# Halved x tiles, key weights in two more pieces and a new order of the stages in a retention block

## Chip, cores and metric

One Trainium2 chip, all 8 cores, one launch. Each core computes 128 of the 1024 tokens. Time is device time in microseconds (us) of the slowest core; the profile is of one execution.

## What is computed

One block over x (1024 tokens, 1024 channels), float32:

```python
h = rms_norm(x, norm_in)
a_in, a_gate, q, k, v, r_gate, g_a, g_b = split(h @ w_in)
ya = pool_mixer(a_in, w_pool, pool_scale) * silu(a_gate)    # windows 2, 4, 8, 16
ya = ya @ w_a
yb = retention(rotary(q), rotary(k), v) * silu(r_gate)      # 4 heads, chunks of 64
yb = yb @ w_b
merged = sigmoid(g_a) * ya + sigmoid(g_b) * yb
out = rms_norm(x + merged @ w_o, norm_out)
```

## The kernel before

**Work and numbers.** Every large product is a sum of three matmuls of float32r halves (`mm3`, L477 to L479): hi*hi, hi*lo, lo*hi. So each operand is split after it lands: ScalarE (ACT) writes the high part (L740, a copy), VectorE (DVE) the low part (L962 for weights, L965 for x and others that carry a gain). Every core computes the keys of all 1024 tokens (so it splits all of x) and queries, gates and outputs of its own 128. The keys of a head are made in PSUM banks `pair[half]`, 512 tokens in each half, from 8 channel tiles k of x. DVE turns them into rotated keys (`rope_keys`, L995) and frees the bank. `scores` multiplies them with the queries, `take_scores` scales and decays the result into `s_f`, `split_s` splits that (`s_hi`, `s_lo`), and `sum_x` and `values` then give the retention output as (scores * x) * v weights. `o_norm` takes squares on ACT (L872), a power on GpSimd (L940) and four products on DVE (L1179), on which the next transposes of TensorE (PE) wait.

**Stream.** Weights come as 512 KB entries (128 x 1024 float32) from `in_wstream` into `w_raw`, five slots deep (`RAW`). A "unit" is such an entry of a block: in a projection it feeds six 512-column matmuls. Units are split into a ring of five (`RING`), and from `FIRST_WIDE`, which is the unit of `sum_x` 1, into a ring of ten that uses room freed by the keys. SyncE (SP) issues the loads in order (`load`, L417) and waits until the split of the entry five places before is done.

**Order.** `STEPS` is written out by hand. PE walks through it as it stands. `split_order` (L182) makes from it `WORK`, the order of ACT, DVE and GpSimd: ahead of each block it puts the units up to that block's last and some more, as many as the last `("ahead", n)` says. SP's loads follow `WORK` too. All engines are in order, so a unit that has not landed also holds back what stands behind it on ACT.

**Start.** `FIRST_PIECES` gives the order in which the first entries are loaded and split: for k = 0 to 3 a piece of the first head's key weights (128 x 256) and the two 512-token halves of tile k of x, then the rest of the key weights in one piece (128 x 1024), then tiles 4 to 7 whole (128 x 1024). `FIRST_KEYS` is the order in which `first_keys` uses them: tiles 0 to 3 with both halves each, then the first halves of tiles 4 to 7, then their second halves. It waits on counts of `x_lo_s` and `wk_lo_s`. Behind the first pieces stand in `WORK`: `("wk", 1, 0)`, `("own", 0)`, `("rope", 0, 0)`, `("trig", 0)`, `("trig", 1)`, `("wk", 1, 1)`.

Of the kernel before, what the change touches and what calls it, by code (L numbers as in the profile page):

```python
# [104 lines left out]
FIRST_PIECES = tuple(piece for k in range(4) for piece in (("wk", k), ("x", 2 * k), ("x", 2 * k + 1))) + (("wk", 4),) + \  # L105
    tuple(("x", n) for n in range(8, len(X_PIECES)))
# [12 lines left out]
    ("stat", 8), ("stat", 9), ("rope", 0, 1), ("keys", 1, 1, 0), block("q", 0), ("ahead", 3), ("q_rope", 0),
    ("stat", 3), ("keys", 1, 0, 1), ("trig", 2), ("spread", 0), ("q_turn", 0), block("q", 1), ("scores", 0),  # L120
    ("q_rope", 1), ("rope", 1, 0), ("ahead", 3), ("stat", 1), block("a_in", 0), ("pool_rows", 0), ("ahead", 2),
    ("keys", 1, 1, 1), ("stat", 0), ("scores", 1), ("stat", 4), block("a_in", 1), ("pool", 0), ("pool_rows", 1),
    ("wk", 2, 0), ("wk", 2, 1), ("rope", 1, 1), block("a_in", 2), ("keys", 2, 0, 0), ("keys", 2, 1, 0), ("stat", 6),
    ("stat", 7), ("pool", 1), ("pool_rows", 2), block("a_in", 3), ("stat", 2), ("pool", 2), ("pool_rows", 3),
    ("stat", 5), ("take", 0), ("take", 1), ("keys", 2, 0, 1), block("a_gate", 0), ("ahead", 5), ("scores", 2),
    ("take", 2), ("scores", 3), ("wk", 3, 0), block("mix", 0), ("rope", 2, 0), ("wk", 3, 1), ("keys", 2, 1, 1),
    ("q_turn", 1), block("a_gate", 1), ("keys", 3, 0, 0), ("pool", 3), block("g_a", 0), ("take", 3), ("rope", 2, 1),
    ("keys", 3, 1, 0), block("mix", 1), block("g_a", 1), ("ya_turn", 0), ("keys", 3, 0, 1), ("scores", 4),
    ("rope", 3, 0), block("w_a", 0), block("w_a", 1), ("scores", 5), ("take", 4), ("take", 5), ("keys", 3, 1, 1),
# [1212 lines left out]
```

## Time and profile before

| what | value |
|---|---|
| time, median of 3 runs | 337.41 us (317.2 to 337.77) |
| the profiled execution | 318.1 us |
| its span (slowest core, 0) | 316.2 us |
| spans of the 8 cores | 311.4 to 316.2 us |
| PE busy | 299.9 us, 95% |
| DVE busy | 242.4 us, 77% |
| ACT busy | 185.0 us, 58% |
| read from HBM on the core | 77.62 MB |

The profiled execution's own time, 318.1 us, is the span of its slowest core and 1.9 us around it. Busy times are sums over the span.

### The profile page before, as it was taken

How to read it: one execution, taken by the hardware profiler on the slowest of the kernel's cores; microseconds unless marked ns; L12 is line 12 of the kernel's file. 1: busy time of each engine (PE TensorE's matmuls, PEld its weight loads, DVE VectorE, ACT ScalarE, POOL GpSimd, SP SyncE). 2: the span in 40 equal slices, each digit the busy share in tenths (PEclk: the TensorE clock that was granted, in tenths of full speed). 3: DMA queues.
4: the chain of work that ended last, by engine and by line, in shares of the span. 5: the costliest groups of instructions: out<-in, count | busy, mean ns of one | idle time of the engine just before them, and what ended most of it. 6: DMA issues, size and time to landing. Idle time of an engine off the chain costs nothing.

```text
span 316.2 us, 4946 instructions; the slowest of 8 cores (311.4 to 316.2 us)
## 1 busy us (share of the span) xinstructions
PE 299.9 (95%) x1504; PEld 253.6 (80%) x1504; DVE 242.4 (77%) x299; ACT 185.0 (58%) x255; POOL 11.7 (4%) x29
## 2 busy tenths in 40 slices
PE   6799999999999999999999998999999997999892
PEld 6677788799989898888888887888888885888671
DVE  0668877688887768989687899777777878958593
ACT  2675556725543667365453788675665769655352
POOL 1000010000003000000000000000000004000001
PEclk9799999999999999999999999999999997999998
DMA  5999799885949697578818987998999997899721
GB/s 128 306 325 300 224 268 301 279 245 176 311 144 294 214 280 253 150 257 274 251 55 254 319 288 259 289 293 282 286 278 293 301 309 241 236 283 304 241 68 66
DMA packets 23289, 78.47 MB, mean 248 GB/s; under 512 B 2720, under 2 KB 3616, under 8 KB 23264
## 3 DMA queue, kind: packets, MB, share of 16 engines
q1 hardware_dynamic: 22656, 76.61, 78.9%
q0 software_dynamic: 320, 1.31, 1.1%
q8 instruction: 13, 0.21, 0.3%
q10 hardware_dynamic: 288, 0.24, 0.2%
q14 instruction: 12, 0.10, 0.1%
HBM read 77.62 MB, written 0.52 MB: 247 GB/s over the span
## 4 chain that ended last, share of the span: by engine, by line
PE 78%; DMA 8%; DVE 4%; issue 3%; SPq 3%; ACT 2%; POOL 0%; POOLq 0%; DVEq 0%; ACTq 0%
PE pair L477 10%; PE proj L477 10%; PE proj L478 10%; PE proj L479 10%; PE pair L479 9%; PE pair L478 9%; PE turn L654 4%; DMA x_raw<-in_x_turned 4%; PE proj L558 4%; PE turn L479 3%; PE turn L478 3%; PE turn L477 3%; DMA w_raw<-in_wstream 2%; DMA trig_q<-in_trig_q 2%; PE turn L638 2%
## 5 line engine op out<-in xcount | busy, mean ns | idle before, releaser
L740 ACT ACTIVATE ring_hi<-w_raw 128x1024 fp32r<-128x1024 f32 x81 | 84.9, 1059 | 62.7 <-DMA w_raw<-in_wstream 38.5
L962 DVE TENSOR_TENSOR ring_lo<-w_raw,ring_hi 128x1024 fp32r<-128x1024 f32 x81 | 96.3, 1221 | 23.8 <-ACT ring_hi L740 22.4
L477 PE MATMUL pair<-x_hl,wk_hi 128*128 128x512 f32 x128 | 51.2, 400 | 3.8 <-DVE x_hl L965 3.8
L478 PE MATMUL pair<-x_hl,wk_hi 128*128 128x512 f32 x128 | 50.4, 394 | 0.0
L479 PE MATMUL pair<-x_hl,wk_lo 128*128 128x512 f32 x128 | 50.4, 394 | 0.0
L477 PE MATMUL proj<-ring_hi,own_hl 128*128 128x512 f32 x82 | 33.2, 405 | 0.0
L478 PE MATMUL proj<-ring_lo,own_hl 128*128 128x512 f32 x82 | 32.8, 400 | 0.0
L479 PE MATMUL proj<-ring_hi,own_hl 128*128 128x512 f32 x82 | 32.6, 397 | 0.0
L477 PEld LDWEIGHTS pair<-x_hl,wk_hi 128*128 128x128 f32 x128 | 24.4, 191 | 10.1 <-issue 5.3
L479 PEld LDWEIGHTS pair<-x_hl,wk_lo 128*128 128x128 f32 x128 | 24.3, 190 | 5.2
L478 PEld LDWEIGHTS pair<-x_hl,wk_hi 128*128 128x128 f32 x128 | 24.5, 191 | 4.8
L962 DVE TENSOR_TENSOR far_lo<-w_raw,far_hi 128x1024 fp32r<-128x1024 f32 x19 | 22.8, 1221 | 4.6 <-ACT far_hi L740 4.5
L740 ACT ACTIVATE far_hi<-w_raw 128x1024 fp32r<-128x1024 f32 x19 | 19.7, 1056 | 6.8 <-DMA w_raw<-in_wstream 6.1
L962 DVE TENSOR_TENSOR wide_lo<-w_raw,wide_hi 128x1024 fp32r<-128x1024 f32 x14 | 17.0, 1223 | 3.4 <-ACT wide_hi L740 3.1
L740 ACT ACTIVATE wk_hi<-w_raw 128x1024 fp32r<-128x1024 f32 (+1 forms) x11 | 9.1, 825 | 16.4 <-PE pair L479 8.6
L477 PEld LDWEIGHTS proj<-ring_hi,own_hl 128*128 128x128 f32 x82 | 15.9, 193 | 3.5
L479 PEld LDWEIGHTS proj<-ring_hi,own_hl 128*128 128x128 f32 x82 | 15.7, 191 | 3.7
L478 PEld LDWEIGHTS proj<-ring_lo,own_hl 128*128 128x128 f32 x82 | 15.7, 191 | 3.3
L740 ACT ACTIVATE wide_hi<-w_raw 128x1024 fp32r<-128x1024 f32 x14 | 14.7, 1059 | 5.3 <-DMA w_raw<-in_wstream 5.0
L962 DVE TENSOR_TENSOR wk_lo<-w_raw,wk_hi 128x1024 fp32r<-128x1024 f32 (+1 forms) x11 | 10.2, 932 | 10.0 <-ACT wk_hi L740 9.8
L558 PE MATMUL proj<-own_hl,ring_hi 128*128 128x264 f32 (+3 forms) x64 | 16.6, 345 | 0.0
L965 DVE SCALAR_TENSOR_TENSOR x_hl<-x_raw,gain,x_hl 128x512 fp32r<-128x512 f32 (+1 forms) x12 | 10.9, 928 | 7.3 <-ACT x_hl L740 7.3
(197 smaller groups left out, 562.7 us busy)
## 6 DMA issues: line engine op xcount, KB each, us to landing
w_raw<-in_wstream SPq DMA_DIRECT2D x113, 512.0 KB, 6.4
w_raw<-in_x_rows SPq DMA_DIRECT2D x9, 512.0 KB, 7.4
w_raw<-in_x_cols SPq DMA_DIRECT2D x8, 512.0 KB, 6.6
x_raw<-in_x_turned SPq DMA_DIRECT2D x8, 256.0 KB, 8.0
x_raw<-in_x_turned SPq DMA_DIRECT2D x4, 512.0 KB, 12.3
decay<-in_decays POOLq DMA_DIRECT2D x4, 320.0 KB, 7.6
trig_k<-in_trig_k SPq DMA_DIRECT2D x2, 512.0 KB, 17.4
w_raw<-in_own_turned SPq DMA_DIRECT2D x2, 376.0 KB, 15.6
```

Of the source, the lines that this page charges most:

```text
L477: nc.tensor.matmul(dst, a_hi, b_hi, start=first, stop=False)
L478: nc.tensor.matmul(dst, a_hi, b_lo, start=False, stop=False)
L479: return nc.tensor.matmul(dst, a_lo, b_hi, start=False, stop=last)
L558: nc.tensor.matmul(both, wh[:, cols], own_hl[:, :, k, 0:rows], start=k == 0, stop=False)
L638: mm = nc.tensor.transpose(bank[:, c * P:(c + 1) * P], src(c), ident)
L654: mm = nc.tensor.matmul(bank[:, cols], keys[:, j, s * TOK:(s + 1) * TOK], q_t[:, 2 * h + j, queries], start=j == 0, stop=j == 1)
L740: return nc.scalar.activation(dst, src, ACT.Copy, scale=scale)
L962: return nc.vector.tensor_tensor(dst, src, hi.bitcast(F32), ALU.subtract)
L965: return nc.vector.scalar_tensor_tensor(out=dst, in0=src, scalar=scale, in1=hi.bitcast(F32), op0=ALU.mult, op1=ALU.subtract)
```

## The change

The x tiles 4 to 7 are loaded and split in halves of 512 tokens: the first halves of all four, then the second halves. The second part of the key weights becomes two pieces of 512 columns, the second of them behind the halves of tiles 4 and 5. `first_keys` waits for each piece of x. `STEPS` has a new order; the changes that the text speaks of: `("rope", 0, 0)` and `("trig", 0)` stand ahead of `("wk", 1, 0)`; `scores` 1 follows `scores` 0 directly; `mix` 0 stands ahead of `scores` 2; `split_s` 0 stands ahead of the units of `r_gate` 1; `sum_x` 1 stands behind all four `r_gate` blocks, so the ring of ten begins at unit 59 and no longer at unit 51, and unit 51 is split behind `split_s` 3; the last look-ahead is 7 and no longer 8, so that one unit less is split ahead of `o_norm`.

```diff
-WK_PIECES = tuple((0, k * DK, (k + 1) * DK) for k in range(4)) + ((1, 0, UNIT),)
+WK_PIECES = tuple((0, k * DK, (k + 1) * DK) for k in range(4)) + ((1, 0, 2 * DK), (1, 2 * DK, UNIT))
 X_PIECES = tuple((k, half * HALF, (half + 1) * HALF) for k in range(4) for half in range(2)) + \
-    tuple((k, 0, SEQ) for k in range(4, KT))
+    tuple((k, half * HALF, (half + 1) * HALF) for half in range(2) for k in range(4, KT))
-FIRST_PIECES = tuple(piece for k in range(4) for piece in (("wk", k), ("x", 2 * k), ("x", 2 * k + 1))) + (("wk", 4),) + \
-    tuple(("x", n) for n in range(8, len(X_PIECES)))
+FIRST_PIECES = tuple(piece for k in range(4) for piece in (("wk", k), ("x", 2 * k), ("x", 2 * k + 1))) + \
+    (("wk", 4), ("x", 8), ("x", 9), ("wk", 5)) + tuple(("x", n) for n in range(10, len(X_PIECES)))
 STEPS = [
-    ("wk", 1, 0), ("own", 0), ("rope", 0, 0), ("trig", 0), ("trig", 1), ("wk", 1, 1), ("keys", 1, 0, 0), ("own", 1),
+    ("rope", 0, 0), ("trig", 0), ("wk", 1, 0), ("own", 0), ("wk", 1, 1), ("trig", 1), ("keys", 1, 0, 0), ("own", 1),
...
-    ("rope", 3, 1), block("r_gate", 0), ("ahead", 6), ("split_s", 0), ("scores", 6), ("take", 6), ("scores", 7),
-    ("take", 7), ("late", 0), ("split_s", 1), ("split_s", 2), ("split_s", 3), ("late", 1), block("r_gate", 1),
-    block("sum_x", 0), block("sum_x", 1), block("values", 0), block("values", 1), block("sum_x", 2),
-    block("r_gate", 2), block("r_gate", 3), block("g_b", 0, 0, 2), block("sum_x", 3), block("values", 2),
-    block("sum_x", 4), ("ahead", 4), ("ahead", 2), ("ahead", 8), block("values", 3), block("sum_x", 5),
+    ("take", 5), ("keys", 3, 1, 1), ("rope", 3, 1), ("ahead", 5), ("split_s", 0), block("r_gate", 0), ("scores", 6),
+    ("take", 6), ("scores", 7), ("take", 7), ("late", 0), ("split_s", 1), ("split_s", 2), ("split_s", 3),
+    ("late", 1), block("r_gate", 1), block("sum_x", 0), block("r_gate", 2), block("r_gate", 3), block("sum_x", 1),
+    block("values", 0), block("sum_x", 2), block("values", 1), block("sum_x", 3), block("values", 2),
+    block("sum_x", 4), block("values", 3), ("ahead", 2), ("ahead", 7), block("sum_x", 5), block("g_b", 0, 0, 2),
     block("values", 4), block("sum_x", 6), block("values", 5), block("sum_x", 7), block("values", 6),
-            engine.wait_ge(wk_lo_s, len(WK_PIECES) - 1 + part if h == 0 else wk_hi_split(h, part))
+            engine.wait_ge(wk_lo_s, (4, 6)[part] if h == 0 else wk_hi_split(h, part))
-                    if half == 0 and k < 5:
-                        pe.wait_ge(wk_lo_s, k + 1)
-                    if half == 0 or k < 4:
-                        pe.wait_ge(x_lo_s, 2 * k + half + 1 if k < 4 else k + 5)
+                    if half == 0 and k in (0, 1, 2, 3, 4, 6):
+                        pe.wait_ge(wk_lo_s, (0, 1, 2, 3, 4, 6).index(k) + 1)
+                    pe.wait_ge(x_lo_s, X_PIECES.index((k, half * HALF, (half + 1) * HALF)) + 1)
```

## Rows read from the trace of the kernel before

**Rows 1.** The page, part 1: busy us, share of the span, instructions

```profile
PE 299.9 (95%) x1504; PEld 253.6 (80%) x1504; DVE 242.4 (77%) x299; ACT 185.0 (58%) x255; POOL 11.7 (4%) x29
```

**Rows 2.** Cores: span and mean granted TensorE clock

```profile
core 0: 316.2 us, clock 0.984
core 1: 311.4 us, clock 0.997
...
core 6: 315.5 us, clock 0.996
```

**Rows 3.** Waits of PE, core 0: total us, times, longest

```profile
PE pair L477 <- DVE x_hl L965: 3.8, 3, 3.3
PE turn L638 <- DVE r_gate L1179: 2.1, 1, 2.1
...
PE turn L477 <- DVE s_lo L962: 0.8, 1, 0.8
```

**Rows 4.** Windows, core 0: busy us by engine; granted clock, DMA share, GB/s

```profile
10.00:36.00 26.00, 25.45 (x105) 20.18 (x105) 18.98 (x26) 14.79 (x21) 0.00 (x0) 0.95 0.99 304
60.00:190.00 130.00, 130.00 (x708) 112.49 (x707) 108.26 (x154) 72.03 (x111) 4.33 (x7) 1.00 0.77 235
190.00:200.00 10.00, 9.20 (x55) 8.07 (x54) 10.00 (x11) 7.92 (x9) 0.00 (x0) 1.00 0.81 255
200.00:260.00 60.00, 60.00 (x305) 51.11 (x305) 45.02 (x42) 39.47 (x42) 0.00 (x0) 1.00 0.94 293
260.00:275.00 15.00, 12.78 (x57) 10.21 (x56) 13.58 (x15) 12.72 (x23) 3.34 (x8) 0.89 0.74 243
```

**Rows 5.** Waits of PE on core 6: 10 to 26 us, then 180 to 270 us

```profile
PE pair L477 <- DVE x_hl L965: 3.9, 5, 1.4
...
PE turn L477 <- DVE s_lo L962: 1.2, 1, 1.2
PE turn L638 <- DVE r_gate L1179: 1.1, 1, 1.1
```

**Rows 6.** Timeline, core 0, PE in `first_keys`: start, us, instruction, idle before it

```profile
22.48 0.47 PE L477 MATMUL pair<-x_hl,wk_hi 128*128 128x512 f32 x1 [0.18 <-DVE x_hl L965]
...
24.48 0.48 PE L477 MATMUL pair<-x_hl,wk_hi 128*128 128x512 f32 x1 [0.37 <-DVE x_hl L965]
```

**Rows 7.** Lines by form: splits of x on DVE: busy us, mean ns

```profile
L965 DVE SCALAR_TENSOR_TENSOR x_hl<-x_raw,gain,x_hl 128x512 fp32r<-128x512 f32 x8 | 5.8, 750 | 6.3 <-ACT x_hl L740 6.3
L965 DVE SCALAR_TENSOR_TENSOR x_hl<-x_raw,gain,x_hl 128x1024 fp32r<-128x1024 f32 x4 | 5.1, 1284 | 1.1 <-ACT x_hl L740 1.0
```

**Rows 8.** Timeline, core 0, SP: four whole tiles of x issued

```profile
8.49 3.17 SPq L448 DMA_DIRECT2D x_raw<-in_x_turned  x4
```

**Rows 9.** Timeline, core 0, DVE: first and last of five instructions of `rope` 0 0

```profile
30.20 1.23 DVE L1005 TENSOR_TENSOR rope_tmp<-pair,trig_k 128x1024 f32<-128x1024 f32 x1 [0.33 <-DMA trig_k<-in_trig_k]
...
33.72 0.69 DVE L1014 TENSOR_TENSOR keys<-rope_tmp 128x512 f32<-128x512 f32 x1
```

**Rows 10.** Timeline, core 0, DVE ahead of `sum_x` 0: unit 51, then `split_s` 1 to 3

```profile
188.51 1.22 DVE L962 TENSOR_TENSOR wide_lo<-w_raw,wide_hi 128x1024 fp32r<-128x1024 f32 x1
189.65 0.35 DVE L1110 TENSOR_TENSOR s_f<-s_f,decay 128x192 f32<-128x192 f32 x1
189.92 2.29 DVE L962 TENSOR_TENSOR s_lo<-s_f,s_hi 128x640 fp32r<-128x640 f32 x3
```

**Rows 11.** Timeline, core 0, ACT: units 90 and 91, then the first square of `o_norm`

```profile
258.99 1.06 ACT L740 ACTIVATE ring_hi<-w_raw 128x1024 fp32r<-128x1024 f32 x1 [1.30 <-DMA w_raw<-in_wstream]
260.25 1.06 ACT L740 ACTIVATE wide_hi<-w_raw 128x1024 fp32r<-128x1024 f32 x1 [0.20 <-DMA w_raw<-in_wstream]
261.22 0.58 ACT L872 ACTIVATE o_junk<-pair 128x512 f32<-128x512 f32 x1
```

**Rows 12.** Chain of waits behind the stop at 264.67: start, us, what

```profile
266.52 0.43 PE proj L477
...
268.98 0.24 PE proj L477
```

More of the change, by code:

```diff
@@ L104 @@
     tuple((k, half) for half in range(2) for k in range(4, KT))
-FIRST_PIECES = tuple(piece for k in range(4) for piece in (("wk", k), ("x", 2 * k), ("x", 2 * k + 1))) + (("wk", 4),) + \
-    tuple(("x", n) for n in range(8, len(X_PIECES)))
+FIRST_PIECES = tuple(piece for k in range(4) for piece in (("wk", k), ("x", 2 * k), ("x", 2 * k + 1))) + \
+    (("wk", 4), ("x", 8), ("x", 9), ("wk", 5)) + tuple(("x", n) for n in range(10, len(X_PIECES)))
 STEPS = [
-    ("wk", 1, 0), ("own", 0), ("rope", 0, 0), ("trig", 0), ("trig", 1), ("wk", 1, 1), ("keys", 1, 0, 0), ("own", 1),
[L119 to L129, printed above, removed]
-    ("rope", 3, 1), block("r_gate", 0), ("ahead", 6), ("split_s", 0), ("scores", 6), ("take", 6), ("scores", 7),
-    ("take", 7), ("late", 0), ("split_s", 1), ("split_s", 2), ("split_s", 3), ("late", 1), block("r_gate", 1),
-    block("sum_x", 0), block("sum_x", 1), block("values", 0), block("values", 1), block("sum_x", 2),
-    block("r_gate", 2), block("r_gate", 3), block("g_b", 0, 0, 2), block("sum_x", 3), block("values", 2),
-    block("sum_x", 4), ("ahead", 4), ("ahead", 2), ("ahead", 8), block("values", 3), block("sum_x", 5),
@@ new lines @@
+    ("rope", 0, 0), ("trig", 0), ("wk", 1, 0), ("own", 0), ("wk", 1, 1), ("trig", 1), ("keys", 1, 0, 0), ("own", 1),
+    ("stat", 8), ("stat", 9), ("rope", 0, 1), ("ahead", 3), ("keys", 1, 1, 0), block("q", 0), ("q_rope", 0),
+    ("stat", 3), ("keys", 1, 0, 1), ("spread", 0), ("q_turn", 0), ("trig", 2), block("q", 1), ("q_rope", 1),
+    ("scores", 0), ("ahead", 3), ("scores", 1), block("a_in", 0), ("rope", 1, 0), ("ahead", 2), ("keys", 1, 1, 1),
+    ("pool_rows", 0), block("a_in", 1), ("pool", 0), ("stat", 1), ("pool_rows", 1), ("wk", 2, 0), ("pool", 1),
@@ new lines @@
+    ("wk", 2, 1), block("a_in", 2), ("keys", 2, 0, 0), ("keys", 2, 1, 0), ("stat", 0), ("stat", 6), ("rope", 1, 1),
+    ("stat", 7), ("pool_rows", 2), ("stat", 2), ("stat", 4), ("pool", 2), ("stat", 5), block("a_in", 3),
+    ("pool_rows", 3), ("take", 0), ("take", 1), ("keys", 2, 0, 1), block("a_gate", 0), block("mix", 0),
+    ("ahead", 1), ("scores", 2), ("ahead", 5), ("scores", 3), ("take", 2), ("take", 3), ("keys", 2, 1, 1),
+    ("wk", 3, 0), ("rope", 2, 0), ("wk", 3, 1), block("a_gate", 1), ("keys", 3, 0, 0), ("pool", 3), ("q_turn", 1),
@@ new lines @@
+    block("g_a", 0), ("keys", 3, 1, 0), ("rope", 2, 1), block("mix", 1), block("g_a", 1), ("ya_turn", 0),
+    ("keys", 3, 0, 1), ("scores", 4), ("rope", 3, 0), block("w_a", 0), block("w_a", 1), ("scores", 5), ("take", 4),
+    ("take", 5), ("keys", 3, 1, 1), ("rope", 3, 1), ("ahead", 5), ("split_s", 0), block("r_gate", 0), ("scores", 6),
+    ("take", 6), ("scores", 7), ("take", 7), ("late", 0), ("split_s", 1), ("split_s", 2), ("split_s", 3),
+    ("late", 1), block("r_gate", 1), block("sum_x", 0), block("r_gate", 2), block("r_gate", 3), block("sum_x", 1),
@@ L327, in build @@
         x_in = [sem(f"x_in{i}") for i in range(len(X_PIECES))]
-        first_wk_in, decay_in = [sem(f"first_wk_in{i}") for i in range(3)], sem("decay_in")
+        first_wk_in, decay_in = [sem(f"first_wk_in{i}") for i in range(5)], sem("decay_in")
         gains_in, trig_k_in, trig_k_in2, trig_q_in, consts_in, stored = (sem(n) for n in (
```

## The prediction

> **What bounds the kernel now.** First the page's busy times: PE works 299.9 of 316.2 us, DVE 242.4, ACT 185.0 [rows 1]. So TensorE is the bound and the question is only where it stands idle. Then the cores: the slowest takes 316.2 us, the fastest 311.4 us for the same work [rows 2]; the time is that of the unluckiest core, and a gain must be had on that one. Then the waits of PE on core 0 [rows 3]: 3.8 us for the splits of x, of which 3.3 us is one wait, 2.1 us for the gated rows of `o_norm`, 0.8 us for the last low half of the scores. The windows [rows 4] show the rest: from 60 to 190 us and from 200 to 260 us PE is never idle. There is a second thing in them. Between 200 and 260 us the DMA engines are 0.94 busy and move 293 GB/s; a unit of 512 KB (0.524 MB) then takes 0.524/0.293 = 1.79 us, while PE uses one up in a projection in six matmuls of 0.24 us [rows 12], 1.44 us. In this stretch the stream has little room, and a unit that is late also holds back ACT.
>
> The profiled execution took 318.1 us, its span 316.2 us and 1.9 us around it. It is 0.9 us above the lowest of the three runs shown and 19.3 us below their median; the same program took both times. The sum is made against 318.1 us and the forecast is for an execution of that kind.
>
> **The first keys.** The waits for x are 3.8 us in all on core 0, but the 3.3 us are ahead of the very first matmul, and the pieces up to tile 3 are loaded in the same order after the change. So this wait stays. What the change can take are the two stops of 0.18 and 0.37 us at tiles 4 to 7 [rows 6]: 0.55 us on core 0. Why they go: for the first halves of tiles 4 to 7 PE needs 4 x 6 x 0.24 = 5.8 us. Before, 512 KB of weights and four whole tiles, 2.62 MB, have to land over that time, 8.6 us at the 304 GB/s of that stretch [rows 4]; after, 512 KB and four halves, 1.57 MB, 5.2 us. Core 6 loses 3.9 us in the same stretch [rows 5]; most of that stands at tiles 0 to 3, whose loads the change leaves alone, and stays. Gain on core 0: 0.55 us; ends 0 (another stop in their place) and 0.55.
>
> What this costs: four more splits on each engine. Two halves take DVE 2 x 0.750 us against 1.284 us [rows 7], 0.22 us more for each tile, 0.86 us in all, beside PE; DVE is busy 18.98 of 26 us there [rows 4], so it is hidden. If it were not, 0.86 us would be the price. Five more DMAs leave SP (four of x, one of weights). Four issues took 3.17 us, 0.8 each [rows 8], so what SP issues behind them (trig_k, the second head's weights, own tokens) leaves up to 5 x 0.8 = 4.0 us later. It queues behind the x tiles in the DMA engines anyway, which are 0.99 busy, so I take 0, and keep 0 and 4.0 as ends. The DMA engines move 304 GB/s with eight halves and four whole tiles mixed [rows 4]; that row shows no loss from the halves.
>
> The Trainium skill speaks against the halves: its page "DMA: Bandwidth & Descriptors", section "Anatomy of one DMA — SWDGE (gpsimd) path", fits a DMA as 2.0 us plus its bytes over 436 GB/s, whatever its size. An estimate from that page for five more DMAs, if nothing of them overlaps, is 5 x 2.0 = 10 us, and the time would be some 326 us; the 0.99 busy share at 304 GB/s says that they overlap.
>
> **Rope first.** DVE now does `rope` 0 0 ahead of the low half of the second head's first weights and of `own` 0. In the trace `rope` 0 0 takes from 30.20 to 34.41, 4.2 us [rows 9], and starts behind the own tokens. After the change it starts when PE has both parts of half 0, that is 5.8 us before `first_keys` ends. 4.2 us later it is done, then comes the split of weights, 1.22 us [rows 10]: 5.4 us of 5.8. PE's next block needs both. So a stop of 0 to 0.3 us may come, I take 0.2 us as a cost. Queued behind the waiting rope on DVE are that split and `own` 0; nobody but PE's next keys waits for them. Core 0 has no stop at this place before, so nothing is won.
>
> **The order between 60 and 190 us.** `scores` 1 next to `scores` 0, `mix` 0 ahead of `scores` 2, `stat` later, `q_turn` 1 behind `keys` 3 0 0: the same instructions on every engine, 0 removed. PE is full for the 130 us and DVE has 22 us free there [rows 4]. I take 0; the ends are 0 and +2.1 us, the largest single stop that this trace has in the steady part [rows 3].
>
> **The scores' split.** Ahead of `sum_x` 0 DVE is busy for all of the ten us [rows 4], and PE stands 0.8 us on the last `s_lo` [rows 3]. In the row before stands unit 51, 1.14 us from its start to the next instruction, ahead of `split_s` 1 to 3 [rows 10]. After the change this unit is behind `split_s` 3. So the last `s_lo` is 1.14 us earlier against a stop of 0.80: the stop goes, gain 0.80 us. (`split_s` 0 ahead of the units only changes places with them.) On core 6 it is 1.1 of 1.2 us [rows 5]. The price: the slot of unit 51 in `w_raw` comes free later, so SP issues one load up to 2.5 us later, and `r_gate` 2 and 3 now run from the ring of five. What it could cost is a rival below.
>
> **o_norm.** ACT does units 90 and 91 ahead of the squares. Unit 90 landed so late that ACT was idle for 1.30 us, unit 91 for 0.20 us more, and the first square came at 261.22 [rows 11]. From it the rows follow through GpSimd and DVE to PE, which stood 2.1 us [rows 3]. With one unit less ahead the square can start at 258.99 + 1.06, 260.05: 1.17 us earlier. Gain: 1.17 us of the 2.1, if the stream is as far as before. Behind the stop PE ran on the lower of its two clock levels (1.2 GHz, matmuls of 0.43 us) for six matmuls before it was back at 0.24 us [rows 12], 6 x 0.19 = 1.1 us. If the stop falls away wholly, this goes too; I don't count it, as some 0.9 us of stop stay.
>
> **Do the gains add?** If the stream sets the time of `o_norm`, what PE gained before it (0.55 + 0.80) only makes the stop longer, and just 1.17 us is left. If it follows PE (its loads are released by DVE, which waits for PE), all add. Before 200 us it followed: DMA share 0.77 in the 130 us [rows 4]. I take all: 0.55 - 0.20 + 0.80 + 1.17 = 2.3 us. 318.1 - 2.3 = 315.8 us. A second limit: core 1 has no large stops left and takes 311.4 us, 4.8 us less; as the time is the maximum over eight cores, each with its own luck, the result can't go far below 313.
>
> **Rivals.** (1) The gains stop at the stream, or another core takes over: core 6 with 315.5 us, 0.7 us below core 0 [rows 2], has a stop of only 1.1 us at `o_norm`. Then 0.7 to 1.2 us are gained, 317.2 us. For it: the DMA share of 0.94; against: core 6 has more to gain at the start than core 0. (2) Everything passes on and the low clock level behind `o_norm` goes as well: 2.3 + 0.9 + 1.1 = 4.3 us, 313.8 us. For it: core 1 shows the same work in 311.4 us. Against: the stop has to close entirely. (3) Slower: `r_gate` 2 and 3 together with `r_gate` 1 are twelve units with only one `sum_x` between them, and up to unit 58 they have the ring of five, where the kernel before has the ring of ten from unit 51. Eight units at 1.79 us against 1.44 us of PE are 2.8 us short; with no lead PE stops for these and has its low clock once, 1.1 us, and the one load issued late adds up to 2.5 us. 2.8 + 1.1 + 2.5 - 2.3 = 4.1: 322.2 us. It decides if the stream has less than two units of lead at the beginning of `r_gate` 2; against it: `w_raw` holds five landed entries while DVE works on the scores, 5 x 1.44 us of PE. (4) The halves cost transfer or issue time after all: 4.0 us at the start less 0.80 and 1.17, 320.1 us. For it the 0.8 us for an issue [rows 8], against it the backlog in the engines. (5) The order in the middle leaves one stop of 2.1 us: 317.9 us.
>
> **Chances.** Forecast 0.47; (1) 0.22; (2) 0.14; (3) 0.08; (4) 0.03; (5) 0.06. Slower by over 2% (above 324.5 us) is the tail of (3) and (4), 0.05; faster by over 2% (below 311.7 us) the tail of (2), 0.06; 2% is about what a measurement of this kernel can tell from no change. The rest, 0.89, is within 2%. The range reaches from a little below (2) to between (4) and (5)'s ends, 312.8 to 320.3 us, and leaves out less than 2 in 10.
>
> **What would show it.** PE's waits for x at tiles 4 to 7 (after some 20 us) are gone on all cores, those ahead of them are still there; no more than 0.3 us ahead of `keys` 1 0 0; the wait for `s_lo` is under 0.2 us; the one for the `r_gate` rows has about 1 us less on the slow cores; PE is full from 60 to 190 and from 193 to 260 us. Wrong if PE waits for `ring_lo` in `r_gate` 2 or 3, if the slowest core has a new stop of 1 us or more anywhere, or if the wait in `o_norm` grows by what was won before it.

## The result, and the profile after

The changed kernel took 340.16 us (338.57 to 341.39, six executions), the kernel before, in turns with it on the same chip, 326.9 us (317.2 to 337.77, six). The ratio is 1.069, with an interval of 1.065 to 1.074: slower, where no change that can be measured was forecast. The profiled execution took 339.81 us, its span 337.9 us.

The first thing to read is not a wait. Cores of the changed kernel: span and mean granted TensorE clock.

```profile
core 0: 312.3 us, clock 0.990
core 1: 317.3 us, clock 0.981
core 2: 332.6 us, clock 0.906
core 3: 335.2 us, clock 0.907
core 4: 337.9 us, clock 0.889
core 5: 335.5 us, clock 0.897
core 6: 311.0 us, clock 0.992
core 7: 314.1 us, clock 0.985
```

Four cores took 311.0 to 317.3 us, about what all eight took before [rows 2]. The other four, in two neighbouring pairs, took some 20 us more at a mean clock of 0.89 to 0.91. One row of the page (the granted clock of core 4 in 40 slices, in tenths) shows it as a single stretch:

```profile
PEclk9598888888888888888888999999999999999789
```

Windows of core 4 (length; PE, PEld, DVE, ACT, POOL busy; granted clock, DMA share, GB/s):

```profile
18.00:22.50 4.50, 4.50 (x21) 3.72 (x21) 2.81 (x4) 2.72 (x5) 0.00 (x0) 1.00 0.98 276
...
22.00:182.00 160.00, 160.00 (x728) 138.70 (x727) 112.69 (x163) 75.84 (x113) 5.49 (x8) 0.81 0.70 218
182.00:310.00 128.00, 126.80 (x641) 107.55 (x641) 103.68 (x106) 87.28 (x113) 3.88 (x9) 1.00 0.88 272
```

PE is busy for all of the 160 us, at 0.81 of the full clock: this is not its level of 1.2 GHz and it did not stand idle ahead of it. 728 matmuls in 160 us are 4.55 per us; the full clock does 708 in 130 us [rows 4], 5.45 per us, and would need 133.7 us. So the stretch costs 26 us. In each of the six executions two or three pairs of cores had a mean clock of 0.89 to 0.91. The kernel before had three long executions of its own, at 335.1 to 337.8 us, whose clocks are not on record; the ratio, here and below, leaves out executions that stand out as slow within their kernel, and as all six of the change were long it sets long ones against the short ones of the kernel before.

The other half of the result stands on the four cores at the full clock. Waits of PE, core 0 (total us, times, longest), which answer to [rows 3]:

```profile
PE pair L477 <- DVE x_hl L963: 3.2, 2, 2.1
PE turn L636 <- DVE merged L1193: 1.6, 1, 1.6
PE pair L477 <- DVE wk_lo L960: 1.6, 1, 1.6
...
PE turn L636 <- DVE r_gate L1177: 0.2, 1, 0.2
```

The wait for `s_lo` (0.8) is gone, that of `o_norm` (2.1) is 0.2, and a new one of 1.6 us stands ahead of `keys` 1 0 0, for the second head's key weights. (Lines are two lower than before.) Core 7 has more of it, 2.8 us:

```profile
PE pair L477 <- DVE x_hl L963: 3.6, 1, 3.6
PE pair L477 <- DVE wk_lo L960: 2.8, 1, 2.8
PE turn L636 <- DVE merged L1193: 2.0, 1, 2.0
```

Windows of core 0 after, the same stretches as in [rows 4]:

```profile
10.00:36.00 26.00, 22.30 (x91) 17.68 (x90) 18.15 (x28) 15.84 (x26) 0.00 (x0) 0.93 0.90 277
60.00:190.00 130.00, 130.00 (x708) 112.43 (x707) 108.84 (x154) 72.68 (x112) 4.47 (x7) 1.00 0.74 237
190.00:200.00 10.00, 10.00 (x53) 8.57 (x52) 9.16 (x10) 7.88 (x10) 0.00 (x0) 1.00 0.82 280
200.00:260.00 60.00, 60.00 (x312) 51.73 (x311) 47.00 (x44) 41.26 (x49) 0.81 (x2) 1.00 0.92 286
260.00:275.00 15.00, 14.77 (x73) 11.98 (x72) 13.74 (x16) 11.56 (x18) 2.95 (x7) 1.00 0.86 276
```

From 60 us on each stretch is as good as before or better: PE has 10.00 of 10 us where it had 9.20, and 14.77 of 15 where it had 12.78. In the first it has 22.30 where it had 25.45, and the DMA engines moved 277 GB/s where they moved 304. On core 7 the timeline of ACT shows what arrived late. Before:

```profile
25.50 1.06 ACT L740 ACTIVATE wk_hi<-w_raw 128x1024 fp32r<-128x1024 f32 x1 [0.26 <-DMA w_raw<-in_wstream]
```

After:

```profile
32.21 1.06 ACT L738 ACTIVATE wk_hi<-w_raw 128x1024 fp32r<-128x1024 f32 x1 [3.86 <-DMA w_raw<-in_wstream]
```

The second head's weights land 6.7 us later, and DVE on core 7 was held by `trig_k` too, so that the rope ahead of their low half began late:

```profile
30.98 1.23 DVE L1003 TENSOR_TENSOR rope_tmp<-pair,trig_k 128x1024 f32<-128x1024 f32 x1 [1.77 <-DMA trig_k<-in_trig_k]
...
34.51 0.69 DVE L1012 TENSOR_TENSOR keys<-rope_tmp 128x512 f32<-128x512 f32 x1
35.37 1.23 DVE L960 TENSOR_TENSOR wk_lo<-w_raw,wk_hi 128x1024 fp32r<-128x1024 f32 x1 [0.17 <-DVE keys L1012]
```

### The profile page after: what moved, and what is told of

It is laid out like the page before. It is cut to its first block, busy times and chain, and to the rows that moved or that the text cites. A ratio compares the mean times of both kernels' runs of the same rounds, so it can differ in the third digit from the quotient of the medians.

```text
span 337.9 us, 4976 instructions; the slowest of 8 cores (311.0 to 337.9 us)
## 1 busy us (share of the span) xinstructions
PE 320.8 (95%) x1504; PEld 274.7 (81%) x1504; DVE 243.1 (72%) x304; ACT 185.6 (55%) x260; POOL 12.0 (4%) x29
## 4 chain that ended last, share of the span: by engine, by line
PE 84%; DMA 7%; DVE 3%; issue 2%; ACT 2%; POOLq 0%; SPq 0%; DVEq 0%; ACTq 0%
PE pair L477 14%; PE pair L478 13%; PE pair L479 13%; PE proj L477 8%; PE proj L478 8%; PE proj L479 8%; PE turn L652 5%; DMA w_raw<-in_wstream 5%; PE proj L556 4%; PE turn L479 3%; PE turn L478 3%; PE turn L477 3%; DMA x_raw<-in_x_turned 2%; PE proj L557 2%; DVE ring_lo L960 1%
## 5 line engine op out<-in xcount | busy, mean ns | idle before, releaser
L477 PE MATMUL pair<-x_hl,wk_hi 128*128 128x512 f32 x128 | 56.0, 437 | 4.6 <-DVE x_hl L963 4.6
L478 PE MATMUL pair<-x_hl,wk_hi 128*128 128x512 f32 x128 | 55.4, 433 | 0.0
L479 PE MATMUL pair<-x_hl,wk_lo 128*128 128x512 f32 x128 | 55.3, 432 | 0.0
L477 PE MATMUL proj<-ring_hi,own_hl 128*128 128x512 f32 x90 | 37.7, 419 | 0.0
L478 PE MATMUL proj<-ring_lo,own_hl 128*128 128x512 f32 x90 | 37.4, 415 | 0.0
L479 PE MATMUL proj<-ring_hi,own_hl 128*128 128x512 f32 x90 | 37.3, 414 | 0.0
L477 PEld LDWEIGHTS pair<-x_hl,wk_hi 128*128 128x128 f32 x128 | 27.9, 218 | 10.4 <-issue 4.7
L478 PEld LDWEIGHTS pair<-x_hl,wk_hi 128*128 128x128 f32 x128 | 27.9, 218 | 5.4
L479 PEld LDWEIGHTS proj<-ring_hi,own_hl 128*128 128x128 f32 x90 | 18.4, 204 | 3.9
L477 PEld LDWEIGHTS proj<-ring_hi,own_hl 128*128 128x128 f32 x90 | 18.4, 204 | 3.7
L963 DVE SCALAR_TENSOR_TENSOR x_hl<-x_raw,gain,x_hl 128x512 fp32r<-128x512 f32 x16 | 11.5, 750 | 10.4 <-ACT x_hl L738 10.4
L788 ACT ACTIVATE w_raw<-w_raw 128x1024 f32<-128x1024 f32 (+1 forms) x10 | 10.6, 1055 | 14.1 <-DMA w_raw<-in_x_rows 14.0
L738 ACT ACTIVATE wk_hi<-w_raw 128x1024 fp32r<-128x1024 f32 (+2 forms) x12 | 9.2, 770 | 16.5 <-PE pair L479 12.4
L652 PEld LDWEIGHTS turn<-q_t,keys 128*128 128x128 f32 x128 | 16.8, 211 | 0.3
```

Of the source, the lines that this page charges most:

```text
L477: nc.tensor.matmul(dst, a_hi, b_hi, start=first, stop=False)
L478: nc.tensor.matmul(dst, a_hi, b_lo, start=False, stop=False)
L479: return nc.tensor.matmul(dst, a_lo, b_hi, start=False, stop=last)
L652: mm = nc.tensor.matmul(bank[:, cols], keys[:, j, s * TOK:(s + 1) * TOK], q_t[:, 2 * h + j, queries], start=j == 0, stop=j == 1)
L738: return nc.scalar.activation(dst, src, ACT.Copy, scale=scale)
L788: nc.scalar.activation(raw, raw, ACT.Square, scale=D_MODEL ** -0.5, accum_out=ms[rows, s:s + 1])\
```

## The experiments

Two questions: does the clock of 0.81 belong to the change, and what does the change do without it? For the second the profile gave two suspects, the pieces of x (late loads ahead of `keys` 1 0 0) and the new order (rope ahead of the split of the weights), and for the pieces then three causes: more DMAs, smaller rows, or the addresses. Each kernel ran in turns with the kernel before on the same chip.

"Rate" is the mean over the eight cores of the GB/s from 16 to 26 us of the profiled execution, where the last tiles of x and what stands behind them are loaded. The columns of stops are the idle time of PE in us, mean over the eight cores, worked out from the same execution: at tiles 4 to 7 (20 to 32 us), ahead of `keys` 1 0 0 (32 to 41), from 180 to 255 (the wait for `s_lo`, and where the text says so `g_lo`), at `o_norm` (255 to 275), and behind it (275 to 310, mostly `merged`). What happens from 41 to 180 us is in no column. A row of stops is one execution, the ratio is made of many; kernels with the same code at a place differ there by a microsecond and more (`o_norm` with the order of before: 0.54 to 2.11), so a single difference of that size shows little. "0.81" counts executions in which cores had the low clock.

| kernel | ratio [95%] | rate | tiles 4-7 | keys 1 0 0 | 180-255 | o_norm | behind | 0.81 |
|---|---|---|---|---|---|---|---|---|
| before (profile of the prediction) | 1 | 318 | 0.92 | 0.19 | 0.77 | 0.89 | 1.66 | |
| e1_repeat | 1.0098 [1.0063, 1.0134] | 268 | 0.26 | 3.04 | 0.09 | 1.28 | 2.68 | 1 of 7 |
| e1_pieces_only | 1.0110 [1.0079, 1.0140] | 282 | 0.11 | 3.41 | 0.74 | 1.26 | 1.69 | 0 of 6 |
| e1_order_only | 1.0033 [1.0008, 1.0059] | 299 | 0.77 | 0.56 | 0 | 1.66 | 2.03 | 1 of 13 |
| e1_rope_back | 1.0161 [1.0129, 1.0193] | 270 | 0 | 3.58 | 0.02 | 0.72 | 2.48 | 0 of 6 |
| e2_split_cols | 1.0018 [0.9990, 1.0045] | 304 | 1.61 | 0.15 | 0.61 | 2.10 | 1.74 | 1 of 12 |
| e2_split_parts | 1.0075 [1.0041, 1.0109] | 244 | 2.80 | 0 | 0.72 | 1.86 | 1.68 | 1 of 12 |
| e2_wide_halves | 0.9965 [0.9944, 0.9987] | 312 | 0.02 | 0.68 | 0.80 | 0.54 | 1.64 | 0 of 12 |
| e2_wide_order | 0.9996 [0.9971, 1.0021] | 301 | 0 | 0.59 | 0 | 1.46 | 2.38 | 0 of 12 |
| e3_x_only | 1.0100 [1.0064, 1.0136] | 280 | 0.16 | 3.50 | 0.68 | 1.23 | 1.72 | 1 of 12 |
| e3_wk_only | 1.0045 [1.0015, 1.0075] | 317 | 1.24 | 0.06 | 0.97 | 1.34 | 1.86 | 1 of 12 |
| e3_x_dense | 0.9997 [0.9964, 1.0029] | 313 | 0 | 1.82 | 0.73 | 2.11 | 1.64 | 2 of 12 |
| e3_order_ahead8 | 1.0064 [1.0026, 1.0102] | 300 | 0.45 | 0.56 | 0.16 | 2.93 | 1.76 | 2 of 12 |
| f1_repeat2 | 1.0068 [1.0042, 1.0094] | 282 | 0 | 1.71 | 0 | 0.95 | 2.02 | 0 of 6 |
| f1_apart | 1.0066 [1.0043, 1.0089] | 277 | 1.70 | 0.06 | 0.62 | 0.59 | 1.72 | 0 of 11 |
| f1_wide_s51 | 0.9998 [0.9976, 1.0020] | 313 | 0 | 0.59 | 0.58 | 0.90 | 1.76 | 0 of 12 |
| f1_wide_both | 0.9981 [0.9957, 1.0005] | 316 | 0 | 0.44 | 0.82 | 0 | 1.81 | 1 of 12 |
| g1_halves | 0.9987 [0.9960, 1.0014] | 314 | 0.04 | 0.39 | 0.46 | 0.98 | 1.63 | 0 of 12 |
| g1_both | 0.9990 [0.9957, 1.0023] | 316 | 0.02 | 1.04 | 0.33 | 0.02 | 1.93 | 2 of 12 |

**The change again (e1_repeat).** No edit.

> The changed kernel once more. Theory A (the change draws the low mean clock: in each of its six executions at least two pairs of cores ran 160 us at 0.81): nearly all executions are at 338 to 342 us, with two or more pairs of cores at a mean clock under 0.91, while the kernel before, run beside it, has executions at 317 to 319 us. Theory B (the low clock is drawn by the chip and the hour, whatever the kernel): the kernel before and this one show it in about the same share of executions. Theory C (the time is lost in the kernel's own waits): cores at a mean clock above 0.97 are also 20 us longer than before; the profile of the change already speaks against it (311.0 to 317.3 us).

Measured: 322.79 us against 319.51, and only one execution of seven (339.81 us) had the clock of 0.81. The 7% did not come back; what did is 1.0%, 3.3 us, with a stop of 3.0 us ahead of `keys` 1 0 0.

**The pieces alone (e1_pieces_only)**, and **the order alone (e1_order_only)**: the two halves of the change's diff. The first takes the new `WK_PIECES`, `X_PIECES`, `FIRST_PIECES` and their waits and leaves `STEPS`, the second takes `STEPS` and leaves the rest. The line that turned out to matter in the first:

```diff
-    tuple((k, 0, SEQ) for k in range(4, KT))
+    tuple((k, half * HALF, (half + 1) * HALF) for half in range(2) for k in range(4, KT))
```

> The x halves and the two pieces of key weights alone, with the order of the stages of before. If the denser start draws the low clock (theory A1): all executions at 336 to 341 us. If the new order does it (A2): as the kernel before, some executions at 317 us or a little below. By B the same share as the kernel before. Undisturbed cores: no stop of PE at keys 1 0 0 over 0.5 us, s_lo stop 0.4 to 2 us as before.

> The new order of the stages alone, with the pieces of before. By A1 executions at 317 us among those at 337; by A2 all at 338 to 341 us; by B as the kernel before. Undisturbed cores: a stop of 1 to 3 us at keys 1 0 0 (rope 0 0 ahead of the split of weights), no stop at s_lo, o_norm stop under 0.5 us.

Measured: the pieces alone cost the whole of it, 1.1%. The stops at tiles 4 to 7 are gone, 0.92 to 0.11, as forecast, and 3.41 us stand ahead of `keys` 1 0 0 instead. On core 6, waits of PE:

```profile
PE pair L477 <- DVE rope_tmp L1008: 3.5, 1, 3.5
```

and the timeline of PE there, start and us of each matmul:

```profile
31.73 0.39 PE L479 MATMUL pair<-x_hl,wk_lo 128*128 128x512 f32 x1
35.59 0.76 PE L477 MATMUL pair<-x_hl,wk_hi 128*128 128x512 f32 x1 [3.47 <-DVE rope_tmp L1008]
36.14 0.63 PE L478 MATMUL pair<-x_hl,wk_hi 128*128 128x512 f32 x1
36.56 0.63 PE L479 MATMUL pair<-x_hl,wk_lo 128*128 128x512 f32 x1
...
39.08 0.39 PE L479 MATMUL pair<-x_hl,wk_lo 128*128 128x512 f32 x1
39.31 0.40 PE L477 MATMUL pair<-x_hl,wk_hi 128*128 128x512 f32 x1
```

Behind the stop PE runs at 1.2 GHz, one start each 0.43 us, and from 39.08 at 2.4 GHz, one each 0.23 us. Over 30 to 50 us the mean granted clock of the eight cores is 0.92, and 1.00 in the kernel before, which is some 1.5 us more (an estimate: 20 us times 0.08). Sum: 3.2 us of new stop, 1.5 of clock, 0.8 saved at the tiles, 3.9 us; measured 3.2.

The order alone is 0.3% slower (the medians differ by 1.7 us). The stop at `s_lo` is gone on all cores, but 0.55 to 0.56 us stand ahead of `keys` 1 0 0 on each of the eight, not the 1 to 3 us expected; the stop at `o_norm`, expected under 0.5 us, is 1.66; and the last wait for `merged` is longer. Core 2, waits of PE:

```profile
PE turn L638 <- DVE r_gate L1179: 2.2, 2, 1.6
PE turn L638 <- DVE merged L1195: 1.8, 1, 1.8
...
PE pair L477 <- DVE wk_lo L962: 0.6, 1, 0.6
```

A stop outside the columns stands on the slowest core, 7 (319.5 us), in the middle of the kernel; core 1 has one of 1.26 us at the same place, and the kernel before has no idle PE from 60 to 180 us on any core:

```profile
129.48 0.47 PE L477 MATMUL pair<-x_hl,wk_hi 128*128 128x512 f32 x1 [1.80 <-DVE rope_tmp L1010]
```

**Rope not first (e1_rope_back)**, the change with the head of `STEPS` as before:

```diff
-    ("rope", 0, 0), ("trig", 0), ("wk", 1, 0), ("own", 0), ("wk", 1, 1), ("trig", 1), ("keys", 1, 0, 0), ("own", 1),
+    ("wk", 1, 0), ("own", 0), ("rope", 0, 0), ("trig", 0), ("trig", 1), ("wk", 1, 1), ("keys", 1, 0, 0), ("own", 1),
```

> The changed kernel with the first six entries of the order as before (second head's weights and own tokens ahead of rope 0 0). If the stop of 1.0 to 2.8 us at keys 1 0 0 comes from rope 0 0 standing first on DVE and trig_k ahead of the weights, it falls under 0.5 us on nearly all cores, and undisturbed cores take 1 to 2 us less than the changed kernel. If that stop is what draws the low clock (A3), the executions at 317 us or less come back; otherwise they stay at 336 to 340 us.

Measured: 1.016, worse than the change. Core 1 stood 5.5 us at `keys` 1 0 0, now for rope:

```profile
PE pair L477 <- DVE rope_tmp L1008: 5.5, 1, 5.5
```

So rope first does not make the stop; with late loads it shortens it. The loads themselves are late.

**More DMAs, or smaller ones?** Two kernels double the number of DMAs of tiles 4 to 7 and leave their order. e2_split_cols makes two DMAs of 512 columns (2 KB rows), one right behind the other; e2_split_parts two of 64 partitions (4 KB rows).

```diff
-                    sp.dma_start(x_raw[:, k, first:last], x_turned[k][:, first:last]).then_inc(x_in[n], 16)
+                    for lo, hi in ((first, last),) if n < 8 else ((0, HALF), (HALF, SEQ)):
+                        sp.dma_start(x_raw[:, k, lo:hi], x_turned[k][:, lo:hi]).then_inc(x_in[n], 16)
```

> The kernel before, with each of the whole tiles 4 to 7 of x loaded by two DMAs of 512 columns (2 KB a row), split as before in one operation. Theory D (the 2 KB rows slow the loads of the start): the DMA engines stay full but move some 10 to 20% less between 16 and 24 us, the entries behind x land 2 to 3 us later, PE stops 1 to 4 us at keys 1 0 0 (some 35 us) and the time is 1 to 3 us over the kernel before. Theory E (the number of DMAs and of SP's issues): the same, and the same for the split by partitions. Theory F (the order of the splits and the extra splits on ACT and DVE): no change of the time, 0.997 to 1.003.

> The kernel before, with each of the whole tiles 4 to 7 loaded by two DMAs of 64 partitions each (4 KB a row): as many DMAs as in the split by columns, but long rows. By D no change (0.997 to 1.003, no stop over 0.5 us at 35 us on most cores); by E as the split by columns; by F no change.

Measured: four more DMAs of 2 KB rows cost 0.2%, with an interval from -0.1 to 0.45%, and the rate is 304. Neither the count of DMAs nor rows of 2 KB make the 282 of the change. The other was a poor control: loads over half of the partitions are themselves slow, 244 GB/s, with the stops at tiles 4 to 7 instead.

**Halves in 4 KB rows.** x is laid out in memory by half and tile, so that one DMA with contiguous 4 KB rows brings the same half of two tiles: halves first, with no more DMAs than before. (In SBUF x then lies by half and tile as well.) e2_wide_halves has the order of before, e2_wide_order the new one as well.

```diff
-    tuple((k, 0, SEQ) for k in range(4, KT))
+    tuple(((k, k + 1), half) for half in range(2) for k in (4, 6))
...
+    pairs = x_turned[4:].reshape(2, 2, P, 2, HALF).transpose(3, 0, 2, 1, 4).reshape(4, P, SEQ)
```

> The halves first as in the change, but x is laid out by half and tile, so that one DMA of 4 KB rows brings the same half of two tiles: four DMAs for tiles 4 to 7 as before, eight splits of 512 columns as in the change; the rest of the key weights in one piece, order of the stages as before. By D the stops for x at tiles 4 to 7 are gone or under 0.5 us and none of 1 us or more comes at keys 1 0 0: ratio 0.990 to 1.000. By F (extra splits or their order) the stop at keys 1 0 0 stays, ratio 1.005 to 1.015.

> The same layout with the new order of the stages. By D no stop at keys 1 0 0 beyond the 0.56 us that the new order alone showed, no stop ahead of sum_x 0. If what the new order wins (s_lo, o_norm) reaches the end, 1 to 2 us under wide_halves; if it is lost again as in the order alone (ratio 1.003), the same or 1 us more.

Measured: 0.9965 and 0.9996. Halves as such are good; the stop ahead of `keys` 1 0 0 is 0.68 us and no longer 3.4. The new order takes the gain back.

**Row size or addresses?** Between the change and e2_wide_halves two things differ: rows of 2 KB or 4 KB, and whether what is read together lies together. In the change all first halves are read before the second ones, so its reads take 2 KB and leave out 2 KB; in e2_split_cols the left-out half follows at once. e3_x_dense keeps the pieces of the change, 2 KB rows, and lays each half out contiguously:

```diff
+                    src = x_turned[k][:, first:last] if k < 4 else x_halves[2 * (k - 4) + first // HALF]
+    x_halves = np.ascontiguousarray(x_turned[4:].reshape(4, P, 2, HALF).transpose(0, 2, 1, 3).reshape(8, P, HALF))
```

> Pieces as in the change, order of the stages as before, but in HBM each half of tiles 4 to 7 lies by itself, so that its 2 KB rows follow each other without gaps; SBUF and the number and size of the DMAs are those of the pieces alone. Theory G (all first halves are read together with a stride of 4 KB, so that they touch only every other 2 KB of the memory): 300 GB/s or more between 16 and 26 us (mean of the cores), stop at keys 1 0 0 under 1.5 us on most cores, ratio 0.995 to 1.003. Theory D (the 2 KB rows as such) and E (number of DMAs, SP's issues): as the pieces alone, 282 GB/s, stops of 2 to 6 us, ratio 1.008 to 1.014.

e3_x_only halves x and leaves the key weights whole (its edit below is against the pieces of the change), e3_wk_only splits the weights (the second piece behind tile 4) and leaves x whole.

```diff
-    (("wk", 4), ("x", 8), ("x", 9), ("wk", 5)) + tuple(("x", n) for n in range(10, len(X_PIECES)))
+    (("wk", 4),) + tuple(("x", n) for n in range(8, len(X_PIECES)))
```

> The kernel before with the x halves of the change, the rest of the key weights in one piece. If the halves of x are the cause, ratio 1.006 to 1.014 and stops of 2 to 5 us at keys 1 0 0; if the weights in two pieces are, 0.995 to 1.002.

> The kernel before with the rest of the key weights in two pieces, x whole. If the halves of x are the cause, ratio 0.997 to 1.003; if the weights are, 1.006 to 1.014.

Measured: halves of x alone 1.010 at 280 GB/s, the same halves laid out contiguously 0.9997 at 313, with the split weights in it. Row size is out. Of the stop ahead of `keys` 1 0 0 e3_x_dense keeps 1.82 us (under 1.5 on four of eight cores, where most were expected); that is 0.7 us more than the first two columns of the kernel before together, and why is open. The weights alone have the full rate, 317, and yet 1.0045, where 0.997 to 1.003 was expected. In the profiled execution the time lies outside the columns: from 60 to 180 us core 7, its slowest with 320.6 us, has 2.7 us of stops and core 6 has 1.3 us. Whether the split of the weights makes them stays open; e3_x_dense, which has it too, has 0.9 us there on one core.

The counter-test turns it round. f1_apart is the kernel before, whole tiles in 4 KB rows, whose rows lie 8 KB apart in memory:

```diff
+                    src = x_turned[k][:, first:last] if k < 4 else x_apart[k - 4][:, 0:SEQ]
+    x_apart = np.concatenate([x_turned[4:], np.zeros_like(x_turned[4:])], axis=2)
```

> The kernel before, but in HBM the rows of tiles 4 to 7 of x lie 8 KB apart with 4 KB unused between them; DMAs and SBUF are as before. If gaps in the addresses slow the loads whatever their size: 290 GB/s or less between 16 and 26 us, ratio 1.004 to 1.012. If only 2 KB rows with 2 KB gaps do: 310 GB/s or more, ratio 0.997 to 1.003.

Measured: 1.0066 at 277 GB/s: only the addresses differ from the kernel before, and the loss is there. The windows from 16 to 26 us of core 6 show both sides. Before, 4 KB rows without gaps:

```profile
16.00:26.00 10.00, 8.57 (x36) 6.53 (x37) 7.36 (x8) 6.82 (x7) 0.00 (x0) 1.00 1.00 339
```

The changed kernel, 2 KB rows with gaps:

```profile
16.00:26.00 10.00, 10.00 (x46) 8.29 (x45) 6.37 (x9) 6.21 (x11) 0.00 (x0) 1.00 0.97 279
```

e3_x_dense, 2 KB rows without gaps:

```profile
16.00:26.00 10.00, 10.00 (x46) 8.29 (x45) 7.85 (x12) 6.97 (x12) 0.00 (x0) 1.00 0.98 316
```

f1_apart, 4 KB rows with gaps:

```profile
16.00:26.00 10.00, 10.00 (x45) 8.17 (x45) 5.95 (x6) 5.01 (x5) 0.00 (x0) 0.99 0.99 278
```

The last two columns are the point: the engines are 0.97 to 1.00 busy in all four, and what they move in that time is 316 and more or 278 to 279 GB/s.

The Trainium skill, "DMA: Bandwidth & Descriptors", section "Latency and other measured facts", tells of copies that fall from 207 to 103 GB/s as the row pitch in HBM grows from 512 KiB to 4 MiB, and advises to lay tiles out contiguously. Here the pitch is 4 or 8 KB and the loss is a ninth (318 to 282 GB/s); the advice holds here too, and no run here tests why.

**The look-ahead (e3_order_ahead8).** Theory H: the step from 8 to 7 helps `o_norm` and costs at the end. The order of the change with 8:

```diff
-    block("sum_x", 4), block("values", 3), ("ahead", 2), ("ahead", 7), block("sum_x", 5), block("g_b", 0, 0, 2),
+    block("sum_x", 4), block("values", 3), ("ahead", 2), ("ahead", 8), block("sum_x", 5), block("g_b", 0, 0, 2),
```

> The new order of the stages with the pieces of before, last look-ahead 8 again and not 7. Theory H (one unit less ahead wins at o_norm and loses the same at the end of w_b, where three units and no longer two stand ahead of the last merged rows): the stop at o_norm grows by 0.5 to 1.2 us on the cores where the stream is late and the stop ahead of the last transposes is back at 1.48 us; time within 0.3% of the new order with 7. If look-ahead 7 is a plain gain, 1 us or more longer; if a plain loss, 1 us or more shorter.

Measured: 1.0064 against 1.0033 with 7. The stop at `o_norm` is 2.93 against 1.66 us, larger on seven of eight cores, and that behind it 1.76 against 2.03: 1.3 us for 0.3, in one execution each. The intervals of the two ratios overlap, so the times don't tell whether the 7 is a gain or only moves the stop.

**The change once more, and parts of the order on the good layout.** f1_repeat2 is the change on another chip than e1_repeat's. f1_wide_s51 is e2_wide_halves with unit 51 behind `split_s` 3; f1_wide_both also lowers the look-ahead to 7 ahead of `values` 7 and puts it back to 8 behind `o_norm`.

```diff
-    ("rope", 3, 1), block("r_gate", 0), ("ahead", 6), ("split_s", 0), ("scores", 6), ("take", 6), ("scores", 7),
-    ("take", 7), ("late", 0), ("split_s", 1), ("split_s", 2), ("split_s", 3), ("late", 1), block("r_gate", 1),
+    ("rope", 3, 1), block("r_gate", 0), ("ahead", 5), ("split_s", 0), ("scores", 6), ("take", 6), ("scores", 7),
+    ("take", 7), ("late", 0), ("split_s", 1), ("split_s", 2), ("split_s", 3), ("late", 1), ("ahead", 6), block("r_gate", 1),
...
-    block("values", 7), ("o_norm", 0), block("g_b", 0, 2, 4), ("yb_turn", 0), ("yb_turn", 1), block("g_b", 1),
+    ("ahead", 7), block("values", 7), ("o_norm", 0), ("ahead", 8), block("g_b", 0, 2, 4), ("yb_turn", 0), ("yb_turn", 1), block("g_b", 1),
```

> The changed kernel a third time. If the low clock (two cores or more under a mean of 0.94) is drawn by the chip and the hour, it comes in about as many of these executions as of the kernel before in the same session, one in ten or fewer, and the ratio of the others is 1.007 to 1.014. If the change draws it, in most of them.

> The layout by half and tile (4 KB rows) and of the new order only this: unit 51 is split behind split_s 3. The stop ahead of sum_x 0 (0.37 to 2.2 us before) goes on all cores; if it reaches the end, 0.4 to 0.8 us less than the layout alone (ratio 0.994 to 0.9955), otherwise the same as it (0.9965).

> As the last, and unit 91 behind o_norm with the look-ahead back at 8 after it. The stop at o_norm is 0.3 us or less on nearly all cores and the one at the last merged rows stays at 1.48 us; ratio 0.991 to 0.995. If o_norm follows the stream and not ACT's order, no difference to the last.

Measured: the change 1.0068, 318.66 against 316.46 us. Unit 51 moved alone gives nothing. The wait for `s_lo` is gone on all eight cores in f1_wide_s51, in f1_wide_both and in g1_both, but in each of them four cores wait a little later for `g_lo`, the low half of what `sum_x` gives, up to 2.6 us; that is what the column from 180 to 255 us holds for them (0.58, 0.82, 0.33). On core 6 of f1_wide_both ACT stood for a load that was late ahead of `g_hi`:

```profile
197.32 1.06 ACT L745 ACTIVATE ring_hi<-w_raw 128x1024 fp32r<-128x1024 f32 x1 [2.56 <-DMA w_raw<-in_x_cols]
198.29 0.67 ACT L745 ACTIVATE g_hi<-turn,gain 128x512 fp32r<-128x512 f32 x1
```

and then PE for what follows from it:

```profile
200.62 0.57 PE L485 MATMUL pair<-wide_hi,g_hi 128*128 128x512 f32 x1 [2.58 <-DVE g_lo L971]
```

So this stop moved. With both parts the stop at `o_norm` is 0 on all cores and the ratio 0.9981, whose interval reaches 1. So e2_wide_halves and this one ran once more side by side:

> The layout by half and tile again. If 0.9965 was its worth: ratio 0.994 to 0.999; if it was the session: 0.999 to 1.002.

> The layout and the two parts of the new order again, beside it. If the stops that go (0.8 us ahead of sum_x 0, 0.5 us at o_norm) reach the end: 0.5 to 1.3 us less than the layout alone in the same session; if the slowest core is set by other things: no difference over 0.3 us.

Measured: 0.9987 and 0.9990, both intervals hold 1; the stop at `o_norm` is gone again, 0.02 us, and the time, which is that of the slowest core, is not lower. The halves in contiguous rows are 0.1 to 0.35% below the kernel before, at the limit of what such times can tell. The spans of all eight cores tell more. Their mean, over all executions that the ratio uses, falls from 314.33 to 313.91 us with e2_wide_halves, from 312.49 to 311.82 with g1_halves, and with both parts from 312.44 to 311.47 and from 312.49 to 311.44. So both parts together take 1.0 us off the mean core, twice, and 0.4 to 0.6 off the slowest.

## Why the prediction was wrong

The prediction said 315.8 us and the result was 340.16. Two steps failed. Setting the executions at 337 us aside left out the stretch at 0.81 of the clock, some 19 to 20 of the 22 us above the 318.1 us that the sum started from. And the first keys, whose new cost was put at 0, lost what the change loses outside that stretch: 2 to 3 us, where a gain of 2.3 was forecast (the pieces alone cost 3.2 us in the comparison in which the whole change cost 3.3).

**The first keys, the step of the sum that failed.** The gain was real: the stops at tiles 4 to 7 went. The cost was put at 0: of the 304 GB/s "with eight halves and four whole tiles mixed" the text said that "that row shows no loss from the halves". But the eight halves of that row are loaded as neighbours, first and second half of one tile back to back, so no address is left out. In the change the first halves of four tiles come together. The size of a transfer was compared, and not which addresses are read together. Shown by e3_x_only (280), e3_x_dense (313) and f1_apart (277). What it cost, in the pieces alone, is 3.4 us of stop and on core 6 3.5 us of the low level behind it. SP's issue time, the other suspect, was rightly left out as a large term: four more DMAs cost 0.2%, at most 0.45%.

**Rival (4)** had the right sign and place, the cost of halves at the start, 320.1 us, at a chance of 0.03, and its mechanism, the time to issue, was wrong. Against it stood "the backlog in the engines": a backlog hides an issue, but not a lower rate, and what was behind x in the queue was needed 5.8 us later.

**Rope first.** Forecast 0 to 0.3 us ahead of `keys` 1 0 0, measured 0.56 us on every core with the order alone. Mis-sized at both ends: on core 2 of e1_order_only the matmuls of the second halves start 0.227 us apart, so 24 take 5.45 and not 5.8 us, from 28.93 us on; and rope and split take 5.6 and not 5.4 us, begun 0.4 us behind them:

```profile
29.33 1.23 DVE L1005 TENSOR_TENSOR rope_tmp<-pair,trig_k 128x1024 f32<-128x1024 f32 x1 [2.11 <-PE pair L479]
...
33.72 1.23 DVE L962 TENSOR_TENSOR wk_lo<-w_raw,wk_hi 128x1024 fp32r<-128x1024 f32 x1 [0.17 <-DVE keys L1014]
```

With late loads it is the better place: 322.79 against 323.89 us on one chip, with intervals that just touch.

**The order from 60 to 190 us** cost 0 on core 0 of the changed kernel, as said: it is full, 708 matmuls in 130 us both times. It did not hold on every core: with the order alone cores 1 and 7 stood 1.26 and 1.80 us for rope near 129 us, e2_wide_order has 1.3 us there on its slowest core, and the forecast had a stop of this kind only as rival (5). That the order makes it is not shown, as e3_wk_only has the same stop with the order of before.

**The scores' split** was right about its own stop: 0.77 to 0.04 us in the profile after. Where unit 51 was moved without the rest of the order, a wait for `g_lo` came in its place.

**`o_norm`.** That units ahead of the squares make the stop is right: with the look-ahead lowered ahead of them and unit 91 split behind them, in f1_wide_both and g1_both, it is 0 and 0.02 us in the mean of the cores. That the change takes 1.17 us off it is not shown. On core 0 the stop is 0.2 where it was 2.1, and the first square comes at 258.22 where it came at 261.22 [rows 11]; but in the mean the new order has 1.66 and 1.46 us with whole rows (e1_order_only, e2_wide_order) against 0.89 in the kernel before, so core 0 was partly luck. Against a look-ahead of 8 in the same order the 7 has 1.3 us less, in one execution each. And the step left out the other end: the unit not split ahead is missing later, and what stands behind `o_norm` grows by 0.3 to 0.7 us.

**Do the gains add?** They did not, and the stops say where they went. With the order alone the mean core has 0.77 us less at `s_lo` and 0.15 less at the tiles, but 0.37 more ahead of `keys` 1 0 0, 0.37 more from 41 to 60 us, 0.45 more from 60 to 180, 0.77 more at `o_norm` and 0.37 more behind it: 1.4 us more in all, where the ratio of 1.0033 is 1.1 us. f1_wide_both and g1_both have no stop at `o_norm`, but f1_wide_both has more at `g_lo` and g1_both more ahead of `keys` 1 0 0; against f1_wide_s51 and g1_halves the mean core's span is 0.5 and 0.4 us shorter, the slowest's 0.6 and 0.0. The sums of stops rest on one execution each, so what makes a stop come back elsewhere is argued. Rival (1), gains that stop elsewhere, describes the order best.

**The clock of 0.81**, the larger part of the miss, is in no step and no rival. The median shown, 337.41 us, with two times of three at 337 us, could have said it: the text set them aside as the same program's other kind of execution and gave it no chance. Whether the change draws that clock can be told only in part. In the first comparison it had it in 6 of 6 executions and the kernel before took 335 us or more in 3 of 6, which by chance alone would come about once in eleven; these three are told by their times, as their clocks are not on record. In the later comparisons, on three chips, the change had it in 1 of 13, the kernel before in 6 of 137, and the other kernels in 12 of 180. So it comes to kernels of either kind, also to the one before, and mostly not; that the change makes it more likely is neither shown nor excluded, and no run could bring back the conditions of the first comparison. Outside it the change costs 0.7 to 1.0%: 318.1 us times 1.0068 to 1.0098 is 320.3 to 321.2 us, at or just above the upper end of the range.

## What to carry to other kernels

Before cutting a load, ask which addresses will be read together, not how long a row is: a cut whose second half follows at once cost 0.2%, with an interval that holds 0, and the same cut with the second halves put off cost a ninth of the rate until the tensor was laid out in that order. When a transfer is put ahead, what stands behind it in the queue is late by as much, so price the first consumer of that. When a stop is gone, add up the stops of all cores over the whole span, as it may only have moved. And where the times of a kernel fall into two groups, look at the granted clock of each core first, and give the upper group a chance of its own in the forecast.
